# The index-key branch issued one step later, and GpSimd's third rest ended two steps earlier

## The chip, the cores and the metric

The kernel runs on one core of a Trainium2 chip. The metric is device time in microseconds (us). Before the change three runs gave 2210.72, 2211.55 and 2211.66 us, a median of 2211.55 us.

## The reference, cut to what matters

Two transformer-like layers are run over 256 tokens of width 2048, all in float32. The first layer has 16 meta tokens in front. Its input is normalised and projected by one wide matrix, and a part of the columns makes the index branch: 64 columns for one key `k_i` and 16 for head weights `w_i`. The key is normalised and rotated, and it selects for each query the keys that attention may see.

```python
h = rms_norm(x, norm_g)
proj = h @ w_in
(q_a, k_a, v_a, z_a, q_i, k_i, w_i, q_b, f_b, i_b, z_b, gates) = jnp.split(proj, cuts, axis=-1)
...
qi = apply_partial_rope(q_i.reshape(B, T, H_IDX, D_IDX), *rope_i)
ki = apply_partial_rope(rms_norm(k_i, idx_k_norm_g)[:, :, None, :], *rope_i)[:, :, 0, :]
wi = w_i * (H_IDX ** -0.5 * D_IDX ** -0.5)
o_a = dsa_attention(q, k, v, qi, ki, wi, chunk_ids, topk)
```

The second layer has a long convolution whose filter comes from a small network over position features. The features' first product is summed in extended precision, and this sum is GpSimd's only arithmetic of any length.

## The kernel before, in words

Each weight matrix passes through in chunks of 512 columns. A chunk is eight **steps** (halves of 256 rows), and the steps are numbered through: step 8 is the first of the second chunk. For a step the sync engine's queue loads float32 weights into `raw` (two steps a transfer of 1 MB), ScalarE rounds them into `w_hi` (L803), VectorE writes the remainder `w_lo = raw - w_hi` (L1324), and TensorE multiplies. Each product is three matmuls, hi by hi, hi by lo and lo by hi (L2223 to L2225). A step of 512 columns is 12 matmuls. TensorE may begin step g when the w_lo of step g is there. `w_hi` and `w_lo` have four buffers each, so ScalarE may be up to four steps ahead.

All other work is written by hand into this stream. After its split for step g, each engine runs the pieces whose step number is g (`branch_step`), in program order, and each engine's queue is in order: a piece that waits holds up the next split behind it. The semaphore `half_done` counts the steps that TensorE has finished. In the first steps these pieces belong to the setup: the normalised input h is transposed and split (steps 0 to 7), the meta tokens' columns follow (`META_AT` = 6, so TensorE transposes after step 6, the others work at steps 8 and 9), the row statistics are squared on ScalarE at steps 5, 7 and 9 (L1065), and three vectors of gains are copied out of PSUM on VectorE at step 7 (L1699).

The index-key branch has its own small product, with all its places tied to `KW_AT`. Its 80 columns come in `kw_raw`. ScalarE rounds them into `kw_hi` (L1052) and VectorE makes `kw_lo` (L1693), both at step KW_AT - 2. TensorE does 48 matmuls of 128x272 after step KW_AT. ScalarE copies the result at KW_AT + 3 (L1055), TensorE turns it back after KWT_AT = KW_AT + 4 (L2586), and ScalarE scales it into `kiw` at KWT_AT + 2 (L1074). VectorE normalises the key at KI_AT = KWT_AT + 3, rotates it a step later and copies it into `ki2` another step later. TensorE turns it after KIT_AT = KI_AT + 4 (L2376, L2379), and VectorE copies it to `kit` at KIT_AT + 2 (L1466). What uses `kit` starts after step 26.

GpSimd works through eleven groups of its sum: nine operations on 384 columns (L754), then 24 on 128 columns (L764). It starts when the vectors of L1699 are there. Before four of its operations it rests until `half_done` has reached a given number (`POOL_RESTS`: group, operation, number). The third entry stands before the first operation of group 3. Since the number counts finished steps, 57 is the end of step 56.

Of the kernel before, what the change touches and what calls it, by code (L numbers as in the profile page):

```python
# [63 lines left out]
def hybrid_layers(nc, a, out):  # L64

    ctx = ExitStack()
    with ctx:
# [388 lines left out]


        KEEP = 10
        POOL_RESTS = ((0, 25, 21), (2, 3, 39), (3, 0, 57), (8, 26, 119))
        FF_BANKS = ((0, 1, 4, 5), (2, 3, 6, 7))  # L460
        LB_AT = 12
        VEC_AT = 5
        META_AT = 6
        SQUARE_AT = [5, 7, 9]
        STAT_AT = 10
        KW_AT = 9
        KWT_AT = KW_AT + 4
        KI_AT = KWT_AT + 3
        KIT_AT = KI_AT + 4
# [206 lines left out]
        def _(pool):  # L676
# [58 lines left out]
            def rest_until(g, op):  # L735

                for at_g, at_op, half_step in POOL_RESTS:
                    if (g, op) == (at_g, at_op):
# [46 lines left out]
        def _(act):  # L785
# [256 lines left out]
            def branch_step(g):  # L1042
# [4 lines left out]
                if g == META_AT + 2:  # L1047
                    act.wait_ge(meta_stage, 2)
                    act.activation(h_hi[:, :, 0:META], mg[:, :, :], ACT.Copy).then_inc(meta_stage, 1)
                if g == KW_AT - 2:  # L1050
                    act.wait_ge(kw_in, 16)
                    act.activation(kw_hi[:, :, :], kw_raw[:, :, :], ACT.Copy).then_inc(kw_stage, 1)  # L1052
                if g == KW_AT + 3:
                    act.wait_ge(kw_stage, 3)
# [257 lines left out]
        def _(dve):  # L1312
# [364 lines left out]
            def branch_step(g):  # L1677
# [9 lines left out]
                if g == META_AT + 3:  # L1687
                    dve.wait_ge(meta_stage, 3)
                    dve.tensor_tensor(h_lo[:, :, 0:META], mg[:, :, :], h_hi[:, :, 0:META].bitcast(F32),
                                      ALU.subtract).then_inc(meta_stage, 1)  # L1690
                if g == KW_AT - 2:
                    dve.wait_ge(kw_stage, 1)
# [526 lines left out]
        def _(pe):  # L2219
# [340 lines left out]
            def branch_step(g):  # L2560
# [5 lines left out]
                if g == META_AT:  # L2566
# [5 lines left out]
                    ins.then_inc(meta_stage, 1)  # L2572
                if g == KW_AT:
                    pe.wait_ge(kw_stage, 2)
# [437 lines left out]
```

## Time and profile before

| | before |
|---|---|
| median of three runs | 2211.55 us |
| profiled execution, its own time | 2211.16 us |
| its span, first to last instruction | 2209.4 us |
| TensorE busy | 2198.6 us (100%) |
| VectorE busy | 1374.4 us (62%) |
| ScalarE busy | 996.1 us (45%) |
| GpSimd busy | 358.8 us (16%) |

The share of busy time says which engine fills the span. A timeline row gives the start and the duration of an instruction, in us from the start of the span, and in square brackets the time that its engine sat idle before it and what released it. The engines are PE (TensorE matmuls), PEld (its weight loads), DVE (VectorE), ACT (ScalarE), POOL (GpSimd). Ends of matmuls are modelled, so the start of the next step is the safer mark than the end of the last.

### The profile page before, as it was taken

What the parts mean: (1) busy time and instruction counts of PE and PEld (TensorE: products, weight loads), DVE (VectorE), ACT (ScalarE), POOL (GpSimd) and SP (SyncE); (2) the same over time, 40 slices, a digit from 0 to 9 for tenths busy, and PEclk for the clock granted to TensorE, in tenths of its full rate; (3) what the DMA queues carried; (4) which work ended last, traced back from release to release, by engine and by line L of the source; (5) the groups of instructions that cost most, each with busy time, mean ns of one, the idle gap of its engine ahead of it and who ended that gap; (6) DMA issues with size and microseconds to landing.
All of it is one profiled execution on the core that took longest, in us unless ns stands there. A gap on an engine that the chain in (4) does not pass through costs nothing.

```text
span 2209.4 us, 32388 instructions
## 1 busy us (share of the span) xinstructions
PE 2198.6 (100%) x13174; PEld 1924.4 (87%) x13174; DVE 1374.4 (62%) x1836; ACT 996.1 (45%) x1304; POOL 358.8 (16%) x436
## 2 busy tenths in 40 slices
PE   9999999999999999999999999999999999999999
PEld 7898889988888777899888888899999999988887
DVE  6777557968575566676785546555555555554444
ACT  6446544253444435555544334454433433444443
POOL 6563999760000000000000000000000000000000
PEclk9999999999999999999999999999999999999999
DMA  9555556444465544544565654455555555555553
GB/s 287 180 166 167 182 172 192 145 153 152 153 211 191 210 161 153 190 153 153 162 199 177 199 196 173 170 191 191 190 186 183 183 188 190 190 182 193 180 190 131
DMA packets 253065, 398.56 MB, mean 180 GB/s; under 512 B 9511, under 2 KB 149106, under 8 KB 247440
## 3 DMA queue, kind: packets, MB, share of 16 engines
q1 hardware_dynamic: 249280, 386.62, 53.0%
q0 software_dynamic: 3616, 10.35, 1.8%
q8 instruction: 72, 1.18, 0.2%
q14 instruction: 33, 0.27, 0.0%
q10 hardware_dynamic: 64, 0.14, 0.0%
HBM read 394.99 MB, written 2.10 MB: 180 GB/s over the span
## 4 chain that ended last, share of the span: by engine, by line
PE 94%; DVE 2%; ACT 1%; DMA 1%; issue 1%; SPq 0%; ACTq 0%; DVEq 0%
PE ps L2223 18%; PE ps L2225 18%; PE ps L2224 18%; PE ps L2861 8%; PE ps L2862 7%; PE ps L2863 7%; PE ps L2311 2%; PE ps L2312 2%; PE ps L2313 2%; PE ps L2804 2%; PE ps L2806 2%; PE ps L2805 2%; DMA raw<-w_in 1%; PE ps L2498 1%; DVE w_lo L1324 1%
## 5 line engine op out<-in xcount | busy, mean ns | idle before, releaser
L1324 DVE TENSOR_TENSOR w_lo<-raw,w_hi 128x1024 fp32r<-128x1024 f32 x719 | 894.9, 1252 | 629.5 <-ACT w_hi L803 623.6
L803 ACT ACTIVATE w_hi<-raw 128x1024 fp32r<-128x1024 f32 x719 | 752.7, 1059 | 725.0 <-PE ps L2225 391.7
L2861 PE MATMUL ps<-h_hi,w_hi 128*128 128x256 f32 x1408 | 394.6, 280 | 0.0
L2862 PE MATMUL ps<-h_lo,w_hi 128*128 128x256 f32 x1408 | 392.5, 279 | 0.0
L2863 PE MATMUL ps<-h_hi,w_lo 128*128 128x256 f32 x1408 | 391.6, 278 | 0.0
L2223 PE MATMUL ps<-w_hi,h_hi 128*128 128x512 f32 x704 | 287.7, 409 | 4.4 <-DVE w_lo L1324 3.9
L2225 PE MATMUL ps<-w_hi,h_lo 128*128 128x512 f32 x704 | 277.8, 395 | 0.0
L2224 PE MATMUL ps<-w_lo,h_hi 128*128 128x512 f32 x704 | 276.5, 393 | 0.0
L2863 PEld LDWEIGHTS ps<-h_hi,w_lo 128*128 128x128 f32 x1408 | 264.4, 188 | 0.0
L2862 PEld LDWEIGHTS ps<-h_lo,w_hi 128*128 128x128 f32 x1408 | 264.4, 188 | 0.1
L2861 PEld LDWEIGHTS ps<-h_hi,w_hi 128*128 128x128 f32 x1408 | 264.3, 188 | 0.1
L2223 PE MATMUL ps<-w_hi,x1t 128*128 128x512 f32 x480 | 191.3, 399 | 0.1
L2224 PE MATMUL ps<-w_lo,x1t 128*128 128x512 f32 x480 | 190.1, 396 | 0.0
L2225 PE MATMUL ps<-w_hi,x1t 128*128 128x512 f32 x480 | 189.4, 395 | 0.0
L2223 PEld LDWEIGHTS ps<-w_hi,h_hi 128*128 128x128 f32 x704 | 132.6, 188 | 37.4 <-DVE w_lo L1324 5.5
L2225 PEld LDWEIGHTS ps<-w_hi,h_lo 128*128 128x128 f32 x704 | 132.3, 188 | 30.9
L2224 PEld LDWEIGHTS ps<-w_lo,h_hi 128*128 128x128 f32 x704 | 132.6, 188 | 27.7 <-issue 0.7
L2225 PE MATMUL ps<-w_hi,st_lo 128*128 128x512 f32 x352 | 140.4, 399 | 0.0
L2224 PE MATMUL ps<-w_lo,st_hi 128*128 128x512 f32 x352 | 138.7, 394 | 0.0
L2223 PE MATMUL ps<-w_hi,st_hi 128*128 128x512 f32 x352 | 138.0, 392 | 0.0
L2311 PE MATMUL ps<-h_hi,w_hi 128*128 128x272 f32 x384 | 112.0, 292 | 0.0
L2804 PE MATMUL ps<-x1t,w_hi 128*128 128x256 f32 x384 | 111.6, 291 | 0.2
(489 smaller groups left out, 3331.4 us busy)
## 6 DMA issues: line engine op xcount, KB each, us to landing
raw<-w_in SPq DMA_DIRECT2D x163, 1024.0 KB, 5.2
raw<-w_ffn_gate SPq DMA_DIRECT2D x44, 1024.0 KB, 5.1
raw<-w_ffn_up SPq DMA_DIRECT2D x44, 1024.0 KB, 5.1
raw<-w_ffn_down SPq DMA_DIRECT2D x44, 1024.0 KB, 4.8
raw<-w_out SPq DMA_DIRECT2D x32, 1024.0 KB, 5.1
raw<-w_branch SPq DMA_DIRECT2D x16, 1024.0 KB, 5.1
raw<-w_br_hyena SPq DMA_DIRECT2D x8, 1024.0 KB, 5.1
raw<-w_br_attn SPq DMA_DIRECT2D x8, 1024.0 KB, 5.1
```

The lines of the kernel that those rows point to most:

```text
L803: act.activation(w_hi[:, h % 4, :, 0:width], raw[:, h // 2, 2 * (h % 2):2 * (h % 2) + 2, 0:width], ACT.Copy).then_inc(split_hi, 1)
L1324: dve.tensor_tensor(w_lo[:, h % 4, :, 0:width], raw[:, h // 2, 2 * (h % 2):2 * (h % 2) + 2, 0:width], w_hi[:, h % 4, :, 0:width].bitcast(F ...
L2223: pe.matmul(dst, hi, w_h, start=first, stop=False)
L2224: pe.matmul(dst, hi, w_l, start=False, stop=False)
L2225: return pe.matmul(dst, lo, w_h, start=False, stop=last)
L2311: pe.matmul(dst, w_h, h_hi[:, k, :], start=(k == 0), stop=False)
L2312: pe.matmul(dst, w_h, h_lo[:, k, :], start=False, stop=False)
L2313: ins = pe.matmul(dst, w_l, h_hi[:, k, :], start=False, stop=(k == KT - 1))
L2804: pe.matmul(dst, w_h, x_hi, start=(k == 0), stop=False)
L2861: pe.matmul(dst, w_h, h_hi[:, k, META:TM], start=(k == 0), stop=False)
L2862: pe.matmul(dst, w_h, h_lo[:, k, META:TM], start=False, stop=False)
L2863: ins = pe.matmul(dst, w_l, h_hi[:, k, META:TM], start=False, stop=(k == KT - 1))
```

## The change

Two numbers change in the table of places; every other place of the key branch follows from the first.

```diff
-        POOL_RESTS = ((0, 25, 21), (2, 3, 39), (3, 0, 57), (8, 26, 119))
+        POOL_RESTS = ((0, 25, 21), (2, 3, 39), (3, 0, 55), (8, 26, 119))
...
-        KW_AT = 9
+        KW_AT = 10
         KWT_AT = KW_AT + 4
         KI_AT = KWT_AT + 3
         KIT_AT = KI_AT + 4
```

On ScalarE, around the splits of steps 8 and 9 (the two plain `w_hi<-raw` rows at the end of this piece are the splits of steps 8 and 9; `mg` holds the meta tokens' columns):

```order
 L821 ACTIVATE h_hi<-ps,vec_a 128x256 x2
+L1065 ACTIVATE junk,ms<-xt 128x2048
+L803 ACTIVATE w_hi<-raw 128x1024
+L1049 ACTIVATE h_hi<-mg 128x16x16
 L1052 ACTIVATE kw_hi<-kw_raw 128x1280
-L1065 ACTIVATE junk,ms<-xt 128x2048
-L803 ACTIVATE w_hi<-raw 128x1024
-L1049 ACTIVATE h_hi<-mg 128x16x16
 L803 ACTIVATE w_hi<-raw 128x1024
```

The rounding of the key's weights moves from ahead of the split of step 8 to just ahead of the split of step 9. On VectorE in the same place, before the change:

```order
L1693 TENSOR_TENSOR kw_lo<-kw_raw,kw_hi 128x1280
L1699 COPY vec_a<-ps 128x80
L1699 COPY vec_b<-ps 128x74
L1699 COPY vec_c<-ps 128x37
L1324 TENSOR_TENSOR w_lo<-raw,w_hi 128x1024
L1684 TENSOR_TENSOR mg<-ps,vec_a 128x256
L1324 TENSOR_TENSOR w_lo<-raw,w_hi 128x1024
L1689 TENSOR_TENSOR h_lo<-mg,h_hi 128x16x16
```

And with the change:

```order
L1699 COPY vec_a<-ps 128x80
L1699 COPY vec_b<-ps 128x74
L1699 COPY vec_c<-ps 128x37
L1324 TENSOR_TENSOR w_lo<-raw,w_hi 128x1024
L1684 TENSOR_TENSOR mg<-ps,vec_a 128x256
L1693 TENSOR_TENSOR kw_lo<-kw_raw,kw_hi 128x1280
L1324 TENSOR_TENSOR w_lo<-raw,w_hi 128x1024
L1689 TENSOR_TENSOR h_lo<-mg,h_hi 128x16x16
```

The subtraction that makes `kw_lo` moves from ahead of the vector copies to between the subtractions of steps 8 and 9, and the copies stand one instruction earlier. On TensorE the 48 matmuls of the key's product stand after step 10 in place of step 9, with the same instructions in all. GpSimd's own order is unchanged; only the number that it waits for before group 3 is lower by two.

## Rows read from the trace of the kernel before

**Rows 1.** the page: busy time, share of the span, number of instructions

```profile
PE 2198.6 (100%) x13174; PEld 1924.4 (87%) x13174; DVE 1374.4 (62%) x1836; ACT 996.1 (45%) x1304; POOL 358.8 (16%) x436
```

**Rows 2.** TensorE's waits, whole span: total us, times, longest

```profile
PE ps L2223 <- DVE w_lo L1324: 3.9, 7, 1.1
...
PE ps L2498 <- DVE kl L1627: 0.8, 1, 0.8
```

**Rows 3.** timeline of TensorE: steps 8 and 9, key product, step 10

```profile
38.49 0.50 PE L2223 MATMUL ps<-w_hi,h_hi 128*128 128x512 f32 x1 [1.11 <-DVE w_lo L1324]
...
41.49 0.50 PE L2223 MATMUL ps<-w_hi,h_hi 128*128 128x512 f32 x1
...
44.36 0.29 PE L2223 MATMUL ps<-h_hi,kw_hi 128*80 128x272 f32 x1
...
50.36 0.39 PE L2223 MATMUL ps<-w_hi,h_hi 128*128 128x512 f32 x1
...
53.15 0.40 PE L2223 MATMUL ps<-w_hi,h_hi 128*128 128x512 f32 x1
```

**Rows 4.** timeline of ScalarE, steps 7 to 9

```profile
30.56 1.28 ACT L1052 ACTIVATE kw_hi<-kw_raw 128x1280 fp32r<-128x1280 f32 x1
31.72 1.91 ACT L1065 ACTIVATE junk<-xt 128x2048 f32<-128x2048 f32 x1
...
35.41 1.06 ACT L803 ACTIVATE w_hi<-raw 128x1024 fp32r<-128x1024 f32 x1 [1.68 <-issue]
38.80 0.42 ACT L1049 ACTIVATE h_hi<-mg 128x256 fp32r<-128x256 f32 x1 [2.34 <-DVE mg L1684]
39.13 1.05 ACT L803 ACTIVATE w_hi<-raw 128x1024 fp32r<-128x1024 f32 x1
```

**Rows 5.** the load for step 8, issued at 13.2: us to landing

```profile
DMA to landing us min/median/max: 22.1/22.1/22.1
```

**Rows 6.** timeline of VectorE, steps 7 to 9

```profile
31.86 1.49 DVE L1693 TENSOR_TENSOR kw_lo<-kw_raw,kw_hi 128x1280 fp32r<-128x1280 f32 x1 [0.65 <-ACT kw_hi L1052]
33.27 0.23 DVE L1699 COPY vec_a<-ps 128x80 f32<-128x80 f32 x1
...
36.50 1.94 DVE L1324 TENSOR_TENSOR w_lo<-raw,w_hi 128x1024 fp32r<-128x1024 f32 x1 [2.75 <-ACT w_hi L803]
...
40.21 1.22 DVE L1324 TENSOR_TENSOR w_lo<-raw,w_hi 128x1024 fp32r<-128x1024 f32 x1 [1.44 <-ACT w_hi L803]
```

**Rows 7.** timeline of GpSimd, group 0

```profile
34.53 0.82 POOL L754 TENSOR_TENSOR prod<-zf,vec_c 128x384 f32<-128x384 f32 x1
...
36.34 1.02 POOL L754 TENSOR_TENSOR rest<-rest,prod 128x384 f32<-128x384 f32 x1
37.43 1.69 POOL L754 TENSOR_TENSOR part<-zf,w_lo 128x384 f32<-128x384 f32 x1
39.20 1.02 POOL L754 TENSOR_TENSOR rest<-rest,part 128x384 f32<-128x384 f32 x1
40.30 1.82 POOL L754 TENSOR_TENSOR part<-zf,w_hi 128x384 f32<-128x384 f32 x1
```

**Rows 8.** VectorE's subtraction of step 20 and TensorE's start of it

```profile
75.29 1.23 DVE L1324 TENSOR_TENSOR w_lo<-raw,w_hi 128x1024 fp32r<-128x1024 f32 x1
...
79.70 0.40 PE L2223 MATMUL ps<-w_hi,h_hi 128*128 128x512 f32 x1
```

**Rows 9.** end of the third rest: TensorE, VectorE and GpSimd

```profile
196.63 0.49 PE L2334 MATMUL ps<-ident,kvt 128*72 128x128 f32 x3
...
199.71 0.40 PE L2223 MATMUL ps<-w_hi,h_hi 128*128 128x512 f32 x1
...
197.75 1.23 DVE L1324 TENSOR_TENSOR w_lo<-raw,w_hi 128x1024 fp32r<-128x1024 f32 x1
...
202.85 1.12 POOL L754 TENSOR_TENSOR prod<-zf,vec_c 128x384 f32<-128x384 f32 x1 [33.98 <-PE ps L2225]
```

**Rows 10.** GpSimd's fourth rest: us in total, times, longest

```profile
POOL shift L764 <- PE ps L2313: 10.6, 1, 10.6
```

## The prediction

> **What bounds the kernel now.** I read the page's busy times first. TensorE fills 2198.6 us of a span of 2209.4 us [rows 1], so no change of order off TensorE can bring more than the few microseconds in which it stands idle, and a loss needs a new hole in it. TensorE's own waits come next: seven times for a VectorE subtraction `w_lo`, 3.9 us in all, and once for VectorE in the recurrence, 0.8 us [rows 2]. The change issues no new instruction and no longer one, so it acts only through such waits. The question is where a step's `w_lo` comes just before TensorE wants it, and whether something of the moved branch now stands ahead of it. The reader is to go along the timelines of the four engines at steps 7 to 10 with the two order pieces beside them.
>
> Step 8 starts at 38.49 after a wait of 1.11, step 9 at 41.49, then comes the key's product from 44.36 to 50.36, and step 10 [rows 3]. A plain step lasts 53.15 - 50.36 = 2.79 us. So step 9 could have started at 41.28, and the 41.49 hides 0.2 us of waiting: its `w_lo` ends at 40.21 + 1.22 = 41.43 [rows 6]. Steps 8 and 9 run with no reserve at all. The 6.0 us of the key's product behind step 9 are what lets ScalarE and VectorE get ahead again.
>
> **The change part by part.**
>
> *Step 8.* ScalarE starts the split of step 8 at 35.41 after 1.68 us of idleness that the profile ascribes to nothing [rows 4]. The load for it was issued at 13.2 and took 22.1 us to land, which is 35.3 [rows 5]: the split waits for the transfer. Taking `kw_hi` (1.28 us) from in front of it therefore gives nothing there, since the cover is that idleness. What is left is VectorE's part: its `w_lo` begins at 36.50 and takes 1.94 us, where the next one takes 1.22 [rows 6].
>
> The 0.72 us more have a pattern. GpSimd runs an operation from 36.34 to 37.36, and 37.36 + 1.08 is the end of `w_lo`, 38.44. GpSimd's next one is noted at 37.43 with 1.69 us, where a like one (two reads of the feature block and of a small table, L754 `prod`) takes 0.82; so it began some 0.86 later, at 38.29. At 40.21 `w_lo` comes first and takes 1.22, and GpSimd's of 40.30 takes 1.82 [rows 6, 7]. Both read two tensors of SBUF, and one has to wait until the other is through. I use this as a rule of this trace: whoever asks second waits for the rest of the first's operation, and between two operations of GpSimd there are 0.08 us.
>
> GpSimd is started by the vector copies. With `kw_lo` out from ahead of them they can begin at about 31.14 in place of 33.27 (behind the h_lo that before ended shortly after 31.1), so GpSimd runs 2.13 us earlier. In its sequence the operation that overlaps the request at 36.50 is then one of 1.02 us, ending at 37.23. `w_lo` of step 8 ends at 38.31, and step 8 starts at 38.36, 0.13 earlier than before.
>
> *Step 9.* VectorE's `mg` and ScalarE's `h_hi<-mg` follow as before; the latter at 38.67 in place of 38.80 [rows 4]. ScalarE then does `kw_hi`, from 39.00 to 40.28, and starts the split of step 9 only at 40.16 in place of 39.13 (the pitch of `kw_hi` is 31.72 - 30.56 = 1.16). On VectorE `kw_lo` now stands ahead of the `w_lo` of step 9. It asks at 40.30 and blocks for 33.27 - 31.86 = 1.41 us. Without GpSimd: `w_lo` from 41.71 to 42.93, step 9 at 42.99, which is 1.50 us later than 41.49. This is the lower bound of the term. With GpSimd: its operations of group 0, laid out with the durations 0.82 and 1.02 and the gap, put one at 40.17 to 41.00, into which `kw_lo` falls 0.13 us after its start. `kw_lo` runs from 41.00 and gives free at 42.2. GpSimd's next, of 1.02 us, has been waiting since 41.08 and goes first, until 43.22. `w_lo` of step 9 ends at 44.30, and step 9 starts at 44.36, **2.87 us later than before**. If `kw_lo` comes 0.13 us earlier or GpSimd as much later, the order turns: `kw_lo` from 40.30, one GpSimd operation of 0.82 behind it, `w_lo` done at 43.56, step 9 at 43.62, +2.13. The upper bound is three full waits of 1.02 us, one before each of the two `w_lo` and one before `kw_lo`: about +3.7. I take 2.87, since the layout lands there, and keep 1.5 and 3.7 as ends.
>
> The Trainium skill has this as a rule, SBUF — State Buffer, section "SBUF: two separate sides": VectorE and GpSimd share a port pair as an exclusive lock, which a VectorE operation with two SBUF inputs needs too, and the loser is blocked for the whole instruction. By that rule, the trace agrees. The same section has the loser start some 0.115 us after VectorE's end; the trace has GpSimd 0.15 us before it. By the page's figure GpSimd would be 0.27 us later at 40.30, the order would turn, and the estimate would be about +2.2.
>
> *Step 10 and the key's product.* Step 10 must now follow step 9 at once. ScalarE has split step 9 by 41.2, squares the meta tokens (1.90 us, ending near 43.1) and splits step 10 by 44.2. VectorE has the small L1689 and then `w_lo` of step 10, done by 45.9 at the latest. TensorE wants it at 44.36 + 2.79 = 47.15. No wait. The product then takes its 6.0 us, and step 11 begins 2.87 us later than in the kernel before. Nothing gives this back, since TensorE has no idle time left to absorb it.
>
> *The rest of the branch.* The TensorE pieces of the branch keep their durations. ScalarE's `kiw` waits for the turn after step 14, and its split of step 17 stands behind. On VectorE the key's norm moves from step 16 to step 17, beside more rotations and copies of the queries. Adding up what VectorE has to do between there and step 20, its `w_lo` of step 20 is done 1.2 us before TensorE wants it. Before, it was done at 76.52 for 79.70, a reserve of 3.2 us [rows 8]. GpSimd rests here, so nothing lengthens it: no cost, reserve 1.2. If that cover is gone the cost is the overrun alone. The `kit` copy comes a step later and its users start after step 26.
>
> *The third rest.* GpSimd starts group 3 at 202.85 before, and with 55 at the end of step 54, about 196.63 + 0.33 = 196.96 [rows 9]. Now it competes with VectorE at steps 56 to 59. `w_lo` of step 56 asks at 197.75; GpSimd's first operation ends about 197.8. The subtraction then ends at 199.0, TensorE wants it at 199.71 [rows 9]. If GpSimd gets in first it ends at 199.8, a stall of 0.1. Steps 57 to 59 keep about 1 us. I price this at 0, ends 0 and +0.5. What is won is that GpSimd runs 5.9 us ahead until its fourth rest. There it stood 10.6 us [rows 10], and simply stands longer. In between its phase against VectorE changes. The 0.8 us wait in the recurrence [rows 2] lies there, so this is worth between -0.8 and +0.8; I take 0, having no reason for either sign.
>
> Sum against the profiled execution: 2.87 + 0 + 0 + 0 on a span of 2209.4, whose own time is 2211.16. This execution lies 0.39 below the median, and the sum goes onto the median: 2211.55 + 2.87 = **2214.4 us**.
>
> **The rivals.** A change of 0.2%, about what a measurement of this kernel can tell from no change, is 4.4 us.
>
> *The lock stays out of it.* GpSimd's phase leaves `kw_lo` and `w_lo` free, or only one is met. For it: phases are decided by 0.1 us. Against it: GpSimd is busy nearly without gap until about 43 [rows 7]. Time: +1.5 to +2.1, 2213.0 to 2213.7.
>
> *Slower by over 0.2%.* The handover from GpSimd to VectorE hits every two-input operation from step 8 to step 10 in full. Step 8 loses 0.16 more, step 9 starts 3.7 later, and `h_lo` and `w_lo` of step 10 wait for 0.82 and 1.02 as well, so that step 10 comes 0.45 late, and steps 56 to 59 cost 0.5. Together +4.8, 2216.4. It decides when GpSimd's 384-column operations last beyond 45 us; by my layout they end at 43.2.
>
> *Faster.* The earlier GpSimd lets `w_lo` of step 8 go uncontended (-0.7), step 9 finds its `w_lo` in time, and the wait in the recurrence goes (-0.8): -1.5, 2210.1. The second of these speaks against it, since `kw_hi` and `kw_lo` are 1.16 and 1.41 us ahead of a subtraction with no reserve.
>
> *The key's norm overruns.* If steps 18 to 21 stall by 1 us more, the time is 2215.4.
>
> **How the numbers follow.** The forecast with the lock met 0.50; the lock not or once met 0.30; every operation hit 0.06; norm overrun 0.07; faster 0.07. The faster case ends over 0.2% faster only if more goes with it, 0.03. The slow case, and what may add to the norm's, gives 0.06 for slower. The rest, 0.91, is within 0.2%. The range takes in all but the tails: from 2211.4, a little loss cancelled by luck in the recurrence, to 2216.2, the upper bound of step 9 with half a stall beside.
>
> **What would show it.** In the profile after: ScalarE's split of step 8 again near 35.4; step 8 at about 38.4; `kw_lo` between 40.3 and 42.4; step 9 between 43.0 and 45.2, with TensorE waiting 1.5 to 3 us for `w_lo`; step 10 right behind it without a wait, and step 11 at about 56.0 in place of 53.15. GpSimd resumes group 3 about 6 us earlier against TensorE, with no new wait near it. I am wrong if step 9 starts before 42.5, if step 8 moves by more than 0.8 us, or if the new waits lie past step 16.

## The result, and the profile after

The changed kernel takes 2214.84 us (median of 20 runs, 2212.45 to 2216.42) against 2210.76 us (20 runs, 2209.51 to 2212.84) for the kernel before, both on one chip. The ratio is 1.0017 with a 95% interval of 1.0011 to 1.0023: slower by 4.1 us, just inside the 0.2% that I had set as the limit of what can be told from no change. With 20 runs of each the interval does lie above 1. The forecast of 2214.4 us is 0.4 off, and part of that nearness is luck: it was a rise of 2.87 on a median of three runs, 2211.55, where 20 runs have 2210.76. The rise itself came out 1.2 us larger than forecast, and the high base covered 0.8 of this. The steps behind it were not all right either, as the profile shows.

The profiled execution took 2213.94 us with a span of 2212.1, which is 2.8 and 2.7 us more than the one before. The profiled execution of the kernel before lay 0.4 us above the median of its 20 runs and this one 0.9 below, so the two profiles differ by 1.3 us less than the medians do. The busy times, as in [rows 1]:

```profile
PE 2200.0 (99%) x13174; PEld 1926.4 (87%) x13174; DVE 1375.3 (62%) x1836; ACT 994.6 (45%) x1304; POOL 355.1 (16%) x436
```

TensorE's waits, as in [rows 2] (total us, times, longest):

```profile
PE ps L2223 <- DVE w_lo L1324: 5.8, 8, 2.9
PE ps L2350 <- DVE junk L1368: 1.5, 1, 1.5
PE ps L2223 <- DVE w_lo L1383: 0.4, 1, 0.4
```

The longest wait for `w_lo` has gone from 1.1 to 2.9 us, and the wait for `kl` of the recurrence, 0.8 before, is no longer there. Next TensorE's timeline, to be laid beside [rows 3] (start, duration, instruction, idle before it): the starts of step 8 and step 9, two more products of step 9, the last three's first at 47.44, step 10 at 48.13, and step 11.

```profile
37.72 0.50 PE L2223 MATMUL ps<-w_hi,h_hi 128*128 128x512 f32 x1 [0.26 <-DVE w_lo L1324]
...
43.70 0.79 PE L2223 MATMUL ps<-w_hi,h_hi 128*128 128x512 f32 x1 [2.92 <-DVE w_lo L1324]
44.29 0.63 PE L2224 MATMUL ps<-w_lo,h_hi 128*128 128x512 f32 x1
44.72 0.63 PE L2225 MATMUL ps<-w_hi,h_lo 128*128 128x512 f32 x1
...
47.44 0.39 PE L2223 MATMUL ps<-w_hi,h_hi 128*128 128x512 f32 x1
...
48.13 0.39 PE L2223 MATMUL ps<-w_hi,h_hi 128*128 128x512 f32 x1
...
56.92 0.39 PE L2223 MATMUL ps<-w_hi,h_hi 128*128 128x512 f32 x1
```

Step 9 comes 2.21 us later than before and has waited 2.92. Step 11 comes 3.77 later. The 1.56 us between these two are not a wait. The products of step 9 follow one another at 44.72 - 44.29 = 0.43 us. The last three of them, from 47.44 to 48.13, have 0.23 each again, the usual pitch. The window view (busy us and count of TensorE, its loads, VectorE, ScalarE and GpSimd; granted clock; DMA share; GB/s) has the reason:

```profile
34.00:57.00 23.00, 19.82 (x106) 16.60 (x105) 18.00 (x31) 13.64 (x16) 21.05 (x25) 0.93 0.74 246
```

The same stretch of the kernel before:

```profile
34.00:57.00 23.00, 21.89 (x120) 18.40 (x120) 16.41 (x32) 14.84 (x18) 20.87 (x27) 1.00 0.78 256
```

The granted clock is 0.93 here and 1.00 before. Three shorter stretches of the changed kernel say when:

```profile
42.00:43.60 1.60, 0.00 (x0) 0.00 (x0) 1.60 (x2) 1.55 (x4) 1.52 (x2) 1.00 0.04 15
43.60:44.30 0.70, 0.60 (x2) 0.50 (x3) 0.70 (x2) 0.70 (x1) 0.70 (x1) 0.57 0.00 0
44.30:47.60 3.30, 3.30 (x10) 2.64 (x9) 2.96 (x6) 1.21 (x3) 2.83 (x6) 0.57 0.84 272
```

A mean of 0.57 means half clock for 0.6 of the 0.7 us and for 2.8 of the 3.3. Behind the 2.9 us of idleness TensorE ran at half its clock (1.2 in place of 2.4 GHz) for about 3.4 us, from about 43.7 to 47.1. Step 9 thus took 48.13 - 43.70 = 4.43 us in place of 44.36 - 41.49 = 2.87 [rows 3]. Nothing in the prediction had that.

The wait itself is the predicted one. ScalarE, as in [rows 4]:

```profile
35.22 1.06 ACT L803 ACTIVATE w_hi<-raw 128x1024 fp32r<-128x1024 f32 x1 [2.57 <-issue]
38.03 0.42 ACT L1049 ACTIVATE h_hi<-mg 128x256 fp32r<-128x256 f32 x1 [1.76 <-DVE mg L1684]
38.36 1.26 ACT L1052 ACTIVATE kw_hi<-kw_raw 128x1280 fp32r<-128x1280 f32 x1
39.52 1.04 ACT L803 ACTIVATE w_hi<-raw 128x1024 fp32r<-128x1024 f32 x1
```

VectorE, as in [rows 6]:

```profile
36.31 1.36 DVE L1324 TENSOR_TENSOR w_lo<-raw,w_hi 128x1024 fp32r<-128x1024 f32 x1 [4.63 <-ACT w_hi L803]
...
39.65 2.06 DVE L1693 TENSOR_TENSOR kw_lo<-kw_raw,kw_hi 128x1280 fp32r<-128x1280 f32 x1 [1.65 <-ACT kw_hi L1052]
41.64 2.01 DVE L1324 TENSOR_TENSOR w_lo<-raw,w_hi 128x1024 fp32r<-128x1024 f32 x1
...
44.54 2.02 DVE L1324 TENSOR_TENSOR w_lo<-raw,w_hi 128x1024 fp32r<-128x1024 f32 x1
```

GpSimd, as in [rows 7]:

```profile
33.76 0.82 POOL L754 TENSOR_TENSOR prod<-zf,vec_c 128x384 f32<-128x384 f32 x1 [1.39 <-DMA zf<-c_features]
...
39.54 0.83 POOL L754 TENSOR_TENSOR part<-zf,w_hi 128x384 f32<-128x384 f32 x1
40.44 2.12 POOL L754 TENSOR_TENSOR rest<-rest,part 128x384 f32<-128x384 f32 x1
42.64 1.69 POOL L754 TENSOR_TENSOR part<-zf,w_lo 128x384 f32<-128x384 f32 x1
44.41 1.07 POOL L754 TENSOR_TENSOR rest<-rest,part 128x384 f32<-128x384 f32 x1
```

The split of step 8 stays at its transfer (35.22). `kw_hi` and `kw_lo` stand ahead of step 9's pieces. (In ScalarE's order piece of the section on the change, the plain `w_hi<-raw` row is the split of step 9; that of step 8 is the one marked + and -.) `kw_lo` asks at 39.65, 0.1 us into GpSimd's 0.83, and takes 2.06 in place of 1.49; GpSimd's next operation, queued behind it, takes 2.12; `w_lo` of step 9 waits in turn and takes 2.01 in place of 1.22. This is the layout of the prediction in its order and lengths (one operation of 0.8 us met by `kw_lo`, one of 1.0 let in, then `w_lo`), but not with the same operations: `kw_lo` meets the sixth of group 0, where the prediction had it meet the eighth. GpSimd's start was wrong: it moved 0.77 us, not 2.13, since it now waited 1.39 us for its own feature block.

Step 8 starts 0.77 earlier, with a `w_lo` of 1.36 in place of 1.94. Later, at the start of the recurrence, VectorE's last two operations ahead of TensorE's, and GpSimd's beside them, in the kernel before:

```profile
390.19 0.99 DVE L1624 TENSOR_TENSOR ql<-hq,forget 128x512 f32<-128x512 f32 x1
391.11 1.48 DVE L1627 TENSOR_TENSOR kl<-hkey,back 128x1024 f32<-128x1024 f32 x1
391.59 1.32 POOL L764 TENSOR_TENSOR lost<-feat_sum,lost 128x128 f32<-128x128 f32 x1
...
392.65 2.00 PE L2498 MATMUL ps<-ql,kl 128*128 128x64 f32 x16 [0.76 <-DVE kl L1627]
```

and after:

```profile
393.19 0.46 POOL L764 TENSOR_TENSOR total<-feat_sum,prod 128x128 f32<-128x128 f32 x1
...
393.73 0.69 DVE L1624 TENSOR_TENSOR ql<-hq,forget 128x512 f32<-128x512 f32 x1
394.34 1.22 DVE L1627 TENSOR_TENSOR kl<-hkey,back 128x1024 f32<-128x1024 f32 x1
...
395.61 2.00 PE L2498 MATMUL ps<-ql,kl 128*128 128x64 f32 x16
```

The two are 0.30 and 0.26 us shorter, GpSimd having gone into its fourth rest at 393.65, before them, and the wait of 0.76 is gone. The delay, some 3.75 us from step 11 on, falls to 2.96 here, and at step 139 to 2.80. The sum of the profile, by starts of steps against those of before:

| where | later than before, us | what came in |
|---|---|---|
| step 8 | -0.77 | `w_lo` shorter, load 0.19 earlier |
| step 9 | +2.21 | +2.98, key line and lock |
| step 11 | +3.77 | +1.56, half clock |
| recurrence | +2.96 | -0.78, its wait gone |
| step 139 to the end | +2.80 | -0.16 |

The first row is not shown to come from the change (see e2). Without it the sum is 3.6 us.

### The profile page after: what moved, and what is told of

Read it like the earlier page. It is cut to its first block, busy times and chain, and to the rows that moved or that the text cites. A ratio compares the mean times of both kernels' runs of the same rounds, so it can differ in the third digit from the quotient of the medians.

```text
span 2212.1 us, 32388 instructions
## 1 busy us (share of the span) xinstructions
PE 2200.0 (99%) x13174; PEld 1926.4 (87%) x13174; DVE 1375.3 (62%) x1836; ACT 994.6 (45%) x1304; POOL 355.1 (16%) x436
## 4 chain that ended last, share of the span: by engine, by line
PE 94%; DVE 2%; ACT 1%; DMA 1%; issue 1%; SPq 0%; ACTq 0%; DVEq 0%
PE ps L2223 18%; PE ps L2225 18%; PE ps L2224 18%; PE ps L2861 8%; PE ps L2862 7%; PE ps L2863 7%; PE ps L2311 2%; PE ps L2312 2%; PE ps L2313 2%; PE ps L2804 2%; PE ps L2806 2%; PE ps L2805 2%; DMA raw<-w_in 1%; PE ps L2498 1%; DVE w_lo L1324 1%
```

## The experiments

Each was timed beside the kernel before on its chip. Two groups: e0, e1, e2 and e4 with the kernel before at 2209.96 us (33 runs), e3, e5, e6 and e7 with it at 2209.58 us (33 runs). Each experiment has 11 runs. Two theories stood against each other for what the key line costs (its own 1.5 us, or that and GpSimd), and two for why the timed difference is larger than the sum (the clock, or waits that one profile doesn't hold).

**e0: the changed kernel again.** No edit.

> The changed kernel itself, beside the others on the same chip, as their reference. Both theories: 3 to 4.5 us above the kernel before. In its profile step 9 starts 2.9 us after TensorE ran dry, and the granted clock falls for about 3.4 us behind that.

2213.91 us (2212.40 to 2215.18), ratio 1.0017 (1.0008 to 1.0026). The wait is the same, what follows is not:

```profile
43.62 0.80 PE L2223 MATMUL ps<-w_hi,h_hi 128*128 128x512 f32 x1 [2.93 <-DVE w_lo L1324]
44.21 0.63 PE L2224 MATMUL ps<-w_lo,h_hi 128*128 128x512 f32 x1
...
49.33 0.62 PE L2224 MATMUL ps<-w_lo,h_hi 128*128 128x512 f32 x1
49.76 0.42 PE L2225 MATMUL ps<-w_hi,h_lo 128*128 128x512 f32 x1
50.02 0.39 PE L2223 MATMUL ps<-w_hi,h_hi 128*128 128x512 f32 x1
...
52.11 0.29 PE L2223 MATMUL ps<-h_hi,kw_hi 128*80 128x272 f32 x1
```

and the window view of that stretch, columns as above:

```profile
43.00:50.00 7.00, 6.38 (x15) 5.01 (x16) 6.56 (x14) 4.93 (x7) 6.29 (x9) 0.51 0.76 228
```

Half clock now lasts some 6.8 us, from about 43.0, while TensorE still waits, to about 49.8, in the same program after the same wait. The key's product starts at 52.11, 8.49 us after step 9, in place of 2.87 + 2.79 = 5.66: here the clock costs 2.8 us. The mean clock that each run reports sorts the times: 2212.40 at 1.000 (one run), 2213.86 at 0.999 (median of eight), 2215.17 at 0.998 (mean of two). So in these eleven runs the changed kernel has three times, 1.3 to 1.5 us apart, by how long the clock stays down. In the 20 runs of the result the sorting is looser: one at 1.000 (2212.45), 16 at 0.999 (2213.53 to 2216.14), three at 0.998 (2214.88, 2216.22, 2216.42). The clock is given in thousandths, and 6.8 us at half clock in 2212 us come to 0.9985, between two of its values.

**e1: the key branch late, the third rest as before.**

```
-        POOL_RESTS = (..., (3, 0, 55), ...)
+        POOL_RESTS = (..., (3, 0, 57), ...)
```

> Only the key branch a step later, the third rest at 57 as before. Theory (two parts that work apart: the early steps cost 3.8 us by step 11, and the earlier end of the rest gives 0.8 back at the first level of the recurrence, near 392 us): step 11 starts 3.8 us later than before and nothing is given back at the recurrence; 0.7 to 1.0 us slower than the full change, about 4.8 us above the kernel before. Rival (the 0.8 us at the recurrence comes from the shift of the whole program and not from GpSimd): same time as the full change within 0.3 us.

2214.10 us (2212.60 to 2215.23), ratio 1.0018 (1.0009 to 1.0027). In its profile the clock does not fall at all:

```profile
43.09 0.51 PE L2223 MATMUL ps<-w_hi,h_hi 128*128 128x512 f32 x1 [2.91 <-DVE w_lo L1324]
...
43.90 0.39 PE L2223 MATMUL ps<-w_hi,h_hi 128*128 128x512 f32 x1
...
46.01 0.50 PE L2223 MATMUL ps<-w_hi,h_hi 128*128 128x512 f32 x1
```

A wait of 2.91 us can thus leave the clock alone (the mean over 34 to 57 us is 1.00). The last row is step 10. Its `w_lo` was done at 43.93 + 2.03 = 45.96, and the step starts 2.92 us after step 9 in place of 2.79: without a fall of the clock step 10 has a small wait.

The recurrence still waits for `kl` here, 0.46 us. So 0.3 of the 0.76 has gone without the earlier rest (`ql` of L1624 took 0.69 as in the changed kernel, `kl` 1.49 as before). Against e0 the medians differ by only 0.2 us, where the theory wanted 0.7 to 1.0; that is the rival's number, though the wait that stayed speaks for the theory. Held apart by clock, the runs at 1.000 have 2212.85 (four) against 2212.40, which rests on one run of e0. The runs at 0.999 can't be compared: e1's seven lie in two bundles, three from 2213.97 to 2214.33 and four from 2214.77 to 2215.23, and the upper one may hold longer falls. What the rest is worth inside the changed kernel is read from the profiles: e1 starts the recurrence 1.44 us later than the kernel before, having been 1.75 late at step 11, and so gets 0.3 back, where the changed kernel gets 0.8.

**e2: the third rest alone, key branch as before.**

```
-        POOL_RESTS = (..., (3, 0, 57), ...)
+        POOL_RESTS = (..., (3, 0, 55), ...)
```

> Only the third rest at 55, the key branch as before. Theory: steps 1 to 55 as before to 0.1 us, no new wait at steps 56 to 60, the 0.76 us wait of the recurrence gone, so 0.8 to 1.0 us faster than before. Rival (phase luck of the changed kernel, not the rest): the wait at the recurrence stays and the time is that of before within 0.3 us.

2209.30 us (2208.86 to 2210.51), ratio 0.9996 (0.9987 to 1.0005). TensorE starts the recurrence without the wait, behind the same shorter pair:

```profile
389.05 0.69 DVE L1624 TENSOR_TENSOR ql<-hq,forget 128x512 f32<-128x512 f32 x1
389.66 1.22 DVE L1627 TENSOR_TENSOR kl<-hkey,back 128x1024 f32<-128x1024 f32 x1
...
390.93 2.00 PE L2498 MATMUL ps<-ql,kl 128*128 128x64 f32 x16
```

In the profile the gain of the second part is this: 0.78 us there and 0.2 at step 139, and none of the feared stalls at steps 56 to 60, where `w_lo` is done 0.76 us or more ahead. The timed gain, 0.7 us, fits, though its interval includes no change. In this profile step 8 starts 0.93 earlier as well, with the order of before in front of it, because its load came 0.83 us sooner (split at 34.58). So the 0.77 at step 8 in the table above can't be put down to the key branch: the landing of this load scattered from 34.5 to 35.4 over the ten profiles, and step 8 started from 37.12 to 38.49, latest in the kernel before.

**e4: the changed kernel, TensorE kept busy in the hole.** Twelve more products into a bank whose content nobody reads, behind step 8's own. They add work that the kernel doesn't need.

```
+                    if isinstance(q, int) and q == 1 and h == 0:
+                        for _ in range(12):
+                            ins = pe.matmul(ps[5][:, :], left(0, 0)[0], w_hi[:, 0, 0, :], start=True, stop=True)
                     ins.then_inc(half_done, 1)
```

> The changed kernel with 12 further matmuls of 128x512 after the products of step 8, into a bank that nothing uses then and whose contents nobody reads: TensorE works through the time in which it waited for w_lo of step 9. Theory (the clock falls because TensorE stood idle for 2.9 us, and costs 1.6 us more): step 9 starts as in the changed kernel within 0.5 us, its matmuls keep a pitch of 0.23 us, the granted clock stays at full, and the time is 1.3 to 2 us below the changed kernel. Rival (the slow matmuls are slow for another reason, such as ScalarE and VectorE writing the operands at that time): the pitch of 0.43 us stays and the time is that of the changed kernel or above.

2212.31 us (2211.78 to 2212.67), ratio 1.0011 (1.0002 to 1.0020), and the granted clock 1.000 in all 11 runs. TensorE with the twelve, and in step 9:

```profile
40.35 2.96 PE L2290 MATMUL ps<-w_hi,h_hi 128*128 128x512 f32 x12
43.44 0.50 PE L2223 MATMUL ps<-w_hi,h_hi 128*128 128x512 f32 x1
...
44.23 0.39 PE L2223 MATMUL ps<-w_hi,h_hi 128*128 128x512 f32 x1
...
44.92 0.40 PE L2223 MATMUL ps<-w_hi,h_hi 128*128 128x512 f32 x1
```

VectorE is as late as ever (`kw_lo` 2.23 us, `w_lo` 1.84), so step 9 starts when it did. Useless work makes the kernel 1.6 us faster, and ten of e0's eleven runs lie above all eleven of e4's. This goes to the clock, as nothing else was changed. The scatter shrinks from 2.8 to 0.9 us; how much of that is the clock is open, since the kernel before scatters by 2.2 us over its 33 runs, all at full clock. The time is also that of e0's one run at full clock, 2212.40.

**e3: the changed kernel, GpSimd held until step 11.** One more rest, ahead of group 0's operations.

```
+        POOL_RESTS = ((0, 0, 11), (0, 25, 21), ...)
```

> The changed kernel with one more rest of GpSimd: its first group starts only when eleven steps are done, so it runs beside none of the early subtractions. Theory (of TensorE's 2.9 us before step 9 about half is kw_hi and kw_lo standing in line, the other half the waits against GpSimd; the fall of the clock hangs on the length of the idle time): kw_lo takes 1.4 to 1.5 and w_lo of step 9 takes 1.2 us in place of 2.0 each, step 9 starts 1.3 to 1.7 us later than in the kernel before and not 2.2, w_lo of step 10 takes 1.2, the clock stays full, and the time is 2 to 3 us below the changed kernel, 1 to 2 above the kernel before. Rival (the length of the line alone makes the loss): step 9 as late as in the changed kernel, same time within 0.5 us.

2210.40 us (2209.72 to 2210.88), ratio 1.0002 (0.9993 to 1.0011). VectorE with nobody beside it:

```profile
39.09 1.49 DVE L1693 TENSOR_TENSOR kw_lo<-kw_raw,kw_hi 128x1280 fp32r<-128x1280 f32 x1 [1.65 <-ACT kw_hi L1052]
40.49 1.22 DVE L1324 TENSOR_TENSOR w_lo<-raw,w_hi 128x1024 fp32r<-128x1024 f32 x1
```

and TensorE at step 9:

```profile
41.77 0.51 PE L2223 MATMUL ps<-w_hi,h_hi 128*128 128x512 f32 x1 [1.55 <-DVE w_lo L1324]
...
42.58 0.39 PE L2223 MATMUL ps<-w_hi,h_hi 128*128 128x512 f32 x1
```

Step 8 starts at 37.16. The key line alone delays step 9 against step 8 by 1.6 us, where the prediction had 1.50 as its lower bound. The two operations are 0.57 and 0.79 shorter than in the changed kernel, and its delay of 2.98 against this 1.61 makes GpSimd's share some 1.4 us. The clock is 1.000 in all 11 runs: a wait of 1.55 us brought no fall. So holding GpSimd wins twice: by the lock and by the clock behind it. Each beside the kernel before on its own chip, e3 is 0.82 us slower and e0 3.95, a difference of 3.1 that is near 1.4 and 1.5 together.

**e5: the key weights split at step 7 as before, their product still behind step 10.**

```
-                if g == KW_AT - 2:
+                if g == KW_AT - 3:
```

(in ScalarE's and in VectorE's code)

> The changed kernel with kw_hi and kw_lo back at step 7, where they were, while the key's product and all behind it stay one step later, and the rest at 55. Theory (the loss is the split of the key's weights ahead of step 9's, not the later product): step 9 starts as in the kernel before within 0.3 us, step 10 waits at most 0.4 us for its w_lo, no fall of the clock, and the time is that of the kernel with the earlier rest alone, 0.3 to 0.7 us under the kernel before. Rival (the product after step 9 was a cover that steps 10 and 11 need): TensorE stands 1 us or more before step 10, and the time is 1 us or more above the kernel before.

2209.31 us (2208.84 to 2210.45), ratio 0.9998 (0.9989 to 1.0007). VectorE before step 9:

```profile
35.61 1.45 DVE L1324 TENSOR_TENSOR w_lo<-raw,w_hi 128x1024 fp32r<-128x1024 f32 x1 [2.13 <-ACT w_hi L803]
...
38.83 1.23 DVE L1324 TENSOR_TENSOR w_lo<-raw,w_hi 128x1024 fp32r<-128x1024 f32 x1 [1.44 <-ACT w_hi L803]
```

Step 9's `w_lo` follows on its split without a queue. TensorE starts the step at 40.12, 3.00 us after step 8, as before; step 10, which no longer has the product's 6 us ahead of it, follows 2.97 later, 0.2 over the plain step. The late product costs next to nothing; the place of the split costs it all.

**e6: the kernel before with the rest at 55 and GpSimd held until step 10.**

```
+        POOL_RESTS = ((0, 0, 10), (0, 25, 21), (2, 3, 39), (3, 0, 55), (8, 26, 119))
```

> The key branch as before, the third rest at 55, and GpSimd's first group held until ten steps are done. Theory (w_lo of step 8 loses 0.6 to 0.7 us to GpSimd in the kernel before): w_lo of step 8 and 9 take 1.2 us each, step 8 starts 1.25 us after its w_hi was ready, and the time is 0.5 to 0.9 us below the kernel with the earlier rest alone, 1.2 to 1.8 below the kernel before. Rival (GpSimd's work shifted later hits the key's norm at steps 16 to 20, or the transfer behind step 8 decides alone): no gain against the earlier rest alone, within 0.3 us.

2209.07 us (2208.58 to 2209.61), ratio 0.9997 (0.9988 to 1.0006). `w_lo` of step 8 takes 1.23 us and steps 8 to 11 lie 1.25 earlier in the profile, but the timed gain over before is 0.5 us, no more than what the rest alone gave in the other group (0.7). I had expected 1.2 to 1.8. Its profile lies 0.33 us ahead of e2's at step 8 and at the recurrence alike, but that the held GpSimd adds anything is not shown by the times.

**e7: e5 with GpSimd held until step 11.** Both edits.

> The key's weights split at step 7, its product after step 10, the rest at 55, and GpSimd's first group held until eleven steps are done. Theory: as the kernel with the split at step 7, and w_lo of step 8 uncontended, 0.5 to 0.9 us below that one; against the branch at its old place with GpSimd held, within 0.5 us. Rival (the later branch brings the key's norm to steps 17 to 20 beside GpSimd's held work, where 1.5 us of reserve are left): new waits of TensorE at steps 18 to 21, 0.5 us or more slower than the branch at its old place.

2209.02 us (2208.45 to 2209.41), ratio 0.9997 (0.9987 to 1.0006): as e6 within 0.1 us, as expected, and 0.3 below e5, where I had expected 0.5 to 0.9. Of e2, e5, e6 and e7 each lies 0.3 to 0.7 us below the kernel before, and none beats it by more than its interval. They do show that nothing else in the changed kernel costs much: once the split is back in its place (e5, e7), the loss is gone. With GpSimd alone out of the way (e3) 0.8 us of it stays.

## Why the prediction was right, and where it was not

*Step 8, predicted -0.13, was -0.77 in the profile.* The transfer bounded the split, as said. The size was off for two reasons: the load landed 0.19 earlier, and GpSimd, which I had starting 2.13 us earlier by its vector copies alone, was held by its own feature block and stood in another phase. In e2 the step gained 0.93 without any of this. The term is scatter of the load and of the phase, and I had given it as a fixed 0.13. My sign of being wrong stood at 0.8.

*Step 9, predicted +2.87 from 1.5 and 3.7, was +2.21.* Against step 8, which is the fairer measure, the prediction had 3.00 and the profile has 2.98. The mechanism and both parts are shown: e3 has 1.6 us for the line in front and 1.4 for GpSimd, e5 removes the loss by moving the split alone. GpSimd's phase did not come out as laid out: its start was 1.4 us off, and `kw_lo` met another operation. The sum is less luck than that makes it look. In e0 and e4 the lengths stood the other way round, `kw_lo` meeting an operation of 1.02 us and `w_lo` one of 0.83; the two took 2.24 + 1.84 us in e0 in place of 2.06 + 2.01, and in all four profiles with GpSimd beside the late line step 9 came 5.97 to 5.99 us after step 8. My other order, +2.13, did not occur. The rule of the Trainium skill, SBUF — State Buffer, section "SBUF: two separate sides", that the loser is blocked for the whole instruction, agrees with 2.06 and 2.01 beside 1.49 and 1.22; its later handover, which would have turned the order in my layout, was not seen. GpSimd's operation noted at 40.44 ended at 42.56, and so began, with its 1.02 us, about 41.54, 0.17 before the noted end of `kw_lo`.

*Step 10 without a wait* came true only with the help of the half clock. I had its `w_lo` done 1.2 us or more ahead. GpSimd met this subtraction too (2.02 us), and it was done at 46.56, while step 9 at full clock would have ended at 43.70 + 2.79 = 46.49; in e1, at full clock, step 10 came 0.13 late. *Step 11 at about 56.0* was wrong: 56.92. The step that failed is the sentence that the delay of step 9 is carried on unchanged to step 11. It took TensorE's idleness to cost its own length. Behind it the granted clock fell to 1.2 GHz for 0, 3.4 or 6.8 us, and each such stretch costs about 1.5 us (1.56 in the profile; 2.83 for the double one in e0's; 1.46 and 1.31 between the groups of runs in e0). e4 shows that here the fall needs the idleness and that it is the clock that costs; e1's profile shows that the idleness alone does not bring it every time. What decides between the three is open. As most runs report a clock of 0.999, the median holds about one such stretch.

*The rest of the branch, 0*, was right: no new wait past step 16, but reserves at steps 18 to 20 of 1.5 us or more, where I had 1.2 at step 20.

*The third rest, 0 with ends -0.8 and +0.8 for the recurrence*, was -0.78 there and -0.16 at step 139. The value sat at the end of my bound. A sign could have been looked for: the wait in the recurrence was one that GpSimd's operations made, and I did not look at what GpSimd did there. But the 5.9 us that I had would not have settled it. GpSimd went into its fourth rest at 398.05 before; 5.9 earlier is 392.15, still beside `kl`. In the changed kernel its fourth rest lasts 17.98 us in place of 10.62 [rows 10], 7.4 more, and so it was gone in time. And 0.3 of the 0.76 went in e1 without the rest.

*The sum* of 2.87 against a profile of +2.8 came out by cancellation: -0.77, +2.98, +1.56, -0.78, -0.16. At full clock the change costs 2.4 us by e0's one run (2212.40) and e4 (2212.31) against 2209.96, and 1.7 by the one such run of the 20 (2212.45 against 2210.76). The rest of the medians' difference, 1.5 to 2.4 us, is the clock. The rivals: the lock is not left out (e3 against e0). Something of the faster case came true, the recurrence, but not the step that it stood on. The slow case reached nearly its size, +4.1 for +4.8, mostly by a way that I had not listed. Its sign did come: GpSimd's 384-column operations lasted until 45.48, beyond the 45 us that I had named, and step 10's `w_lo` was hit. The norm did not overrun. The upper end of the range does not follow from its own terms: 3.7 and half a microsecond on 2211.55 make 2215.8, not 2216.2.

## What to carry to other kernels

Ahead of a step with no reserve, count what now stands in line before its last operand on each engine, and lay the partner of the lock beside it: each two-input VectorE operation there can let one GpSimd operation through. An idle stretch of TensorE can cost more than its length, so compare the pitch of its products behind a new wait with that before, and sort the runs by mean clock, as far as its three decimals allow, before reading a difference of a microsecond. Look up which engine makes each existing wait that a moved rest might reach, however far down it lies.

## What the runs showed that I had not expected

After a wait of 2.9 us at step 9 the granted clock was halved for 3.4 us in one profile, for 6.8 in another and not at all in a third, with the same instructions on TensorE up to there and the same wait (2.92, 2.93, 2.91); the pitch of 512-column products went from 0.23 to 0.43 us. The mean clocks say that the other runs divide likewise. In e0 the clock fell at about 43.0, when TensorE had stood idle for 2.3 us. After waits of 1.55 us (e3) and 1.11 (before, [rows 3]) the profiles show no fall. The Trainium skill, TensorE: Matmul & The Clock Gate, section "Part 1: The HAM clock gate", says that the gate knows two levels, goes by how busy TensorE has been, and that its point of change differs from run to run; by that rule, these runs agree. A kernel that stands close to such a point has a scatter of its own, 1.3 to 1.5 us between the groups of e0. That filling the hole with useless products makes a kernel faster I would not have tried but for the test.
